# Second mixer: inverse roots by logarithm and exponential, held in PSUM, and the rotation moved forward

**Profile.** One profiled execution on the slowest core, in us unless ns is written; L12 is line 12 of the kernel. 1 busy time (PEld: TensorE's weight loads), 2 busy tenths in 40 slices (PEclk: granted clock), 3 DMA queues, 4 the chain that ended last, 5 costly groups with the idle time before them and its releaser, 6 DMA issues.

```text
span 1290.1 us, 21238 instructions
## 1 busy us (share of the span) xinstructions
PE 1254.8 (97%) x7656; PEld 1070.1 (83%) x7656; DVE 597.9 (46%) x1081; ACT 716.8 (56%) x1096; POOL 715.8 (55%) x335
## 2 busy tenths in 40 slices
PE   5999999999999999999998999999999999999999
PEld 1688668788888888888777658899999987999998
DVE  3424672237444444201167464555543585666621
ACT  3572356336544454322277554777775667877752
POOL 0442234353444444454445033688899874988897
PEclk8999999999999999999999999999999999999999
DMA  9523753741332233533623334555566540655664
GB/s 360 203 97 104 277 198 132 286 168 68 108 103 98 98 103 109 228 114 127 223 86 115 117 144 154 197 197 195 196 212 200 180 144 34 217 198 192 198 208 129
DMA packets 60129, 210.11 MB, mean 163 GB/s; under 512 B 6432, under 2 KB 9760, under 8 KB 59936
## 3 DMA queue, kind: packets, MB, share of 16 engines
q1 hardware_dynamic: 59632, 207.52, 46.7%
q10 hardware_dynamic: 432, 1.70, 0.3%
HBM read 208.15 MB, written 1.05 MB: 162 GB/s over the span
## 4 chain that ended last, share of the span: by engine, by line
PE 73%; POOL 12%; issue 6%; DVE 4%; ACT 2%; DMA 2%; SPq 1%; POOLq 0%; DVEq 0%; ACTq 0%
PE ps L387 52%; POOL wlo L374 12%; PE ps L407 3%; PE ps L525 2%; DMA raw<-wstream 2%; PE ps L408 1%; PE ps L1626 1%; PE ps L1605 1%; PE ps L1221 1%; PE ps L453 1%; PE ps L1209 1%; SPq L347 1%; PE ps L435 1%; PE ps L445 1%; ACT whi L369 1%
## 5 line engine op out<-in xcount | busy, mean ns | idle before, releaser
L374 POOL TENSOR_TENSOR wlo<-raw,whi 128x1024 fp32r<-128x1024 f32 x291 | 687.8, 2383 | 499.9 <-ACT whi L369 499.6
L369 ACT ACTIVATE whi<-raw 128x1024 fp32r<-128x1024 f32 x291 | 306.5, 1056 | 188.2 <-PE ps L387 94.2
L387 PE MATMUL ps<-Hhi_,whi 128*128 128x256 f32 (+1 forms) x1336 | 379.8, 314 | 0.1
L387 PE MATMUL ps<-Hlo_,whi 128*128 128x256 f32 (+1 forms) x1336 | 376.3, 311 | 0.0
L387 PEld LDWEIGHTS ps<-Hhi_,whi 128*128 128x128 f32 x1336 | 255.1, 191 | 16.5 <-issue 4.1
L387 PEld LDWEIGHTS ps<-Hlo_,whi 128*128 128x128 f32 x1336 | 255.1, 191 | 13.6 <-issue 1.4
L387 PE MATMUL ps<-Hhi_,wlo 128*128 128x256 f32 (+1 forms) x1336 | 224.9, 311 | 0.3 <-POOL wlo L374 0.3
L387 PEld LDWEIGHTS ps<-Hhi_,wlo 128*128 128x128 f32 x1336 | 193.8, 191 | 12.9 <-POOL wlo L374 0.5
L829 ACT ACTIVATE u<-ps,par 128x256 f32<-128x256 f32 (+1 forms) x132 | 82.6, 626 | 82.7 <-PE ps L387 78.2
L407 PE MATMUL ps<-hid,whi 128*128 128x512 f32 x352 | 115.8, 383 | 0.2 <-DVE hid L897 0.2
L880 DVE SCALAR_TENSOR_TENSOR u<-ps,par,u 128x255 f32<-128x255 f32 (+1 forms) x132 | 73.2, 555 | 80.8 <-ACT u L829 80.1
(11 more groups left out here) (349 smaller groups left out, 1787.6 us busy)
## 6 DMA issues: line engine op xcount, KB each, us to landing
raw<-wstream SPq DMA_DIRECT2D x367, 512.0 KB, 3.5
Haside_lo<-wstream SPq DMA_DIRECT2D x8, 512.0 KB, 6.4
Haside_hi<-wstream SPq DMA_DIRECT2D x8, 512.0 KB, 9.5
Paside<-wstream SPq DMA_DIRECT2D x4, 512.0 KB, 5.3
XT<-x_t SPq DMA_DIRECT2D x1, 1024.0 KB, 10.4
XT<-ctx_t SPq DMA_DIRECT2D x1, 1024.0 KB, 12.6
memx<-mem_t ACTq DMA_DIRECT2D x1, 1024.0 KB, 5.6
out_t<-XT SPq DMA_DIRECT2D x1, 640.0 KB, 6.4
```

The costliest lines, as they stand in the source:

```text
L369: nc.scalar.activation(whi[:, n % RING, :], raw[:, r % RAWS, :], ACT.Copy).then_inc(S["hi_ready"], 1)
L374: nc.gpsimd.tensor_tensor(wlo[:, r, :], raw[:, r, :], whi[:, n % RING, :].bitcast(F32), ALU.subtract).then_inc(S["lo_ready"], 1)
L387: mm = nc.tensor.matmul(o, a, b, start=start, stop=stop)
```

**Starting point.**

| what | value |
|---|---|
| median of 3 runs | 1292.85 us (1292.79 to 1293.17) |
| profiled execution, its own time | 1292.37 us |
| its span | 1290.1 us |
| busy: TensorE, VectorE, ScalarE, GpSimd | 1254.8, 597.9, 716.8, 715.8 us |
| granted TensorE clock, mean of the span | 0.996 |
| first query up product | 683.64 us |
| first scores | 738.66 us |

**Computes.**

```python
def rmsnorm(x, g):
    xf = x.astype(jnp.float32)
    y = xf * lax.rsqrt(jnp.mean(xf * xf, axis=-1, keepdims=True) + EPS)
    return (y * g.astype(jnp.float32)).astype(x.dtype)

c_q, c_kv, k_pe = jnp.split(h @ w_down, [384, 640], axis=-1)
kv = (rmsnorm(c_kv, kv_lora_norm) @ w_ukv).reshape(B, L, 8, 256)
k_nope, v = kv[..., :128], kv[..., 128:]
k_nope = rmsnorm(k_nope, k_norm[:128])
k_pe = rmsnorm(k_pe, k_norm[128:])[:, :, None, :]
k_pe = apply_axial_rope(k_pe, *rope)          # not for the context tokens
q = split_norm((rmsnorm(c_q, q_lora_norm) @ w_uq).reshape(B, L, 8, 192), q_norm)
q = concatenate([q[..., :128], apply_axial_rope(q[..., 128:], *rope)], axis=-1)
s = einsum('bqhd,bkhd->bhqk', q, k) * 192 ** -0.5     # softmax and p @ v follow
```

**Change tried.** VectorE no longer takes a reciprocal: the latents' roots are made on ScalarE in PSUM as `exp(-0.5 ln(x))`. Normalised latents are written to PSUM; ScalarE makes the high parts of the query latents. The squares of queries move from ScalarE to VectorE. Roots of queries are made in three pairs, those of keys in four pairs, each over its sums in PSUM. The rotary key is rotated after the second up step and the rotary queries after the eighth, not after the thirteenth. The query latents' sums move into the middle of the fifth down tile. Eight products that only kept TensorE running are removed, as is a load of ScalarE's function table ahead of the output projection. The core of the diff, dedented, with removed lines partly left out:

```diff
@@ -1045,7 +1045,8 @@
 def out_act(act, stage, ntok, signal):
     s0 = START[stage]
-    nc.scalar.preload_act_table_set(LN_EXP)
+    if stage != "mo":
+        nc.scalar.preload_act_table_set(LN_EXP)
     def after_residual(m):
         square(act, FOLLOWING[stage], m, ntok, signal)
@@ -1486,9 +1487,9 @@
     name, j, ntok = MLA_SRC[m]
     return kpe[:, :] if name == "kpe" else (ckv if name == "ckv" else cq)[:, j, :]
-def query_root(j):
-    return mrq[:, j, :] if j < 5 else cq[:, 0:2, :].rearrange("p a t -> p (a t)")
+def latent(m):
+    return (ps[:, 4, 0:T], ps[:, 5, 0:T], ps[:, 7, T:TT], ps[:, 7, :], ps[:, 7, :], ps[:, 5, :])[m]
 def down_evict(act, m):
@@ -1527,23 +1528,36 @@
                 nc.tensor.matmul(o, whi[:, n % RING, c], xlo(k), start=False, stop=False)
                 mm = nc.tensor.matmul(o, wlo[:, RAW_OF[n] % RAWS, c], xhi(k), start=False, stop=k == KD - 1)
             mm.then_inc(S["slot_used"], 1)
-        elif m >= 4:
+        elif m == 4:
+            n = START["cq"] + m
+            his, los = tile_products(ps[:, DOWN_BANK[m], 0:ntok], 0, 0, KD, xhi, xlo, True, True)
+            pe.wait_ge(S["hi_ready"], n + 1)
+            for o, c0, width, _, x, start, stop in his:
+                nc.tensor.matmul(o, whi[:, n % RING, c0:c0 + width], x, start=start, stop=stop)
+            down_sums(0)
+            pe.wait_ge(S["lo_ready"], n + 1)
+            for o, c0, width, _, x, start, stop in los:
+                mm = nc.tensor.matmul(o, wlo[:, RAW_OF[n] % RAWS, c0:c0 + width], x, start=start, stop=stop)
+            mm.then_inc(S["slot_used"], 1)
+            mod_turn(pe, 5)
+        elif m == 5:
             column_tile(pe, START["cq"] + m, DOWN_BANK[m], xhi, xlo, ntok)
...
     down_sums(1)
     for s, (n, half) in enumerate(UP):
-        bank = 2 * (s % 2)
+        bank = 2 * ((s + 1) % 2)
         if s == 0:
             pe.wait_ge(S["m_clo"], 3)
+            pe.wait_ge(S["mod_out"], 6)
+        elif s == 1:
             pe.wait_ge(S["m_dn"], 6)
-        elif s == 1:
-            pe.wait_ge(S["mod_out"], 6)
         elif s == 6:
...
             pe.wait_ge(S["m_ev"], s - 1)
+            if s < 8:
+                pe.wait_ge(S["m_qsq"], s - 1)
+            elif s < 12:
+                pe.wait_ge(S["m_ksq"], s - 7)
         his, los = [], []
         if s < 10:
@@ -1565,34 +1579,38 @@
         slot_products(pe, n, 0, his, los, signal=S["m_half"] if half == 0 else None)
         if s == 0:
             down_sums(2)
+        if s == 1:
+            pe.wait_ge(S["m_kpc"], 1)
+            pe.wait_ge(S["late_in"], 16)
+            nc.tensor.matmul(ps[:, 5, 0:T], mlac[:, 0:P], kpe[:, T:TT], start=True, stop=True).then_inc(S["m_sw"], 1)
         if 1 <= s <= 6:
...
             if j == 1:
-                pe.wait_ge(S["m_cstd"], 3)
+                pe.wait_ge(S["m_rot"], 1)
+            if j == 2:
+                pe.wait_ge(S["m_cn"], 6)
+            if j == 3:
+                pe.wait_ge(S["m_clo"], 5)
             if j >= 4:
-                pe.wait_ge(S["m_qlog"], j - 3)
+                pe.wait_ge(S["m_qn"], j - 3)
             nc.tensor.matmul(ps[:, 4 + j % 4, :], ones if j < 4 else blk64, Hf1[:, j, :], start=True, stop=True).then_inc(S["m_qss"], 1)
+        if s == 7:
+            pe.wait_ge(S["m_qn"], 6)
+            for j, x in enumerate((mq[:, 8:10, :], mq[:, 10:12, :])):
+                nc.tensor.matmul(ps[:, 6 + j, :], mlac[:, 0:P], x, start=True, stop=True).then_inc(S["m_sw"], 1)
         if 8 <= s <= 11:
             i = s - 8
             pe.wait_ge(S["m_ksq"], i + 1)
-            if i == 0:
-                pe.wait_ge(S["m_qlog"], 6)
+            if i == 1:
+                pe.wait_ge(S["m_rot"], 2)
             if i >= 2:
-                pe.wait_ge(S["m_klog"], i - 1)
+                pe.wait_ge(S["m_kn"], i - 1)
             for t2 in range(2):
                 mm = nc.tensor.matmul(ps[:, 4 + 2 * (i % 2) + t2, :], ones, Hf1[:, 2 * i + t2, :], start=True, stop=True)
             mm.then_inc(S["m_kss"], 1)
...
     def scores(p, qt):
@@ -1640,7 +1658,7 @@
             mm = nc.tensor.matmul(o, wlo[:, RAW_OF[mo + tile] % RAWS, c], Nhi[:, h, 0:P], start=False, stop=h == MH - 1)
             if h == MH - 1:
                 mm.then_inc(S["slot_used"], 1)
-    keep_running(pe, 7, 4)
+    pe.wait_ge(S["m_kn"], 4)
     mod_products(pe, 1, 8)
     mod_products(pe, 1, 9)
     pe.wait_ge(S["m_rot"], 2)
@@ -1673,7 +1691,9 @@
     def down_std(g):
         m0, cnt, bank, n, ntok = MLA_NORM[g]
         act.wait_ge(S["m_css"], g + 1)
-        std(mrst[:, g, 0:ntok], ps[:, bank, 0:ntok], n).then_inc(S["m_cstd"], 1)
+        root = ps[:, bank, 0:ntok]
+        alink(log_square(root, root, n))
+        inverse_root(root).then_inc(S["m_cstd"], 1)
     for m, (name, j, ntok) in enumerate(MLA_SRC):
         n = START["cq"] + m
         if m >= 3:
@@ -1682,50 +1702,50 @@
         if m == 0:
             act.wait_ge(*normed("mix1"))
         nc.scalar.activation(Hf1[:, m, 0:ntok], mla_dst(m), ACT.Square).then_inc(S["m_csq"], 1)
-        if m >= 1:
+        if m == 2:
+            hi_slot(act, n - 1 + RING)
+        if 2 <= m < 5:
             hi_slot(act, n + RING)
...
             down_std(0)
+            for k in range(3):
+                act.wait_ge(S["m_cn"], k + 1)
+                nc.scalar.activation(cqhi(k), in_turn(latent(k)), ACT.Copy).then_inc(S["m_chi"], 1)
     down_std(1)
+    hi_slot(act, START["cq"] + 5 + RING)
     for s, (n, half) in enumerate(UP):
         up_done(act, s)
-        b = 2 * (s % 2)
+        b = 2 * ((s + 1) % 2)
         if s < 6:
             nc.scalar.activation(mq[:, 2 * s:2 * s + 2, :], ps[:, b:b + 2, 0:T], ACT.Copy).then_inc(S["m_ev"], 1)
...
         elif s < 10:
...
                                  ps[:, b:b + 2, :].rearrange("p t (i a) -> p t a i", a=2), ACT.Copy).then_inc(S["m_ev"], 1)
+        if s == 0:
+            down_std(2)
+            act.wait_ge(S["m_cn"], 5)
+            nc.scalar.activation(kpe[:, :], ps[:, 5, :], ACT.Copy).then_inc(S["m_kpc"], 1)
         if half != 0 and n + RING < START["mo"]:
             hi_slot(act, n + RING)
...
+        if s in (2, 4, 6):
+            j = s - 2
+            act.wait_ge(S["m_qss"], j + 2)
+            roots = ps[:, 4 + j % 4:6 + j % 4, :]
+            log_square(roots, roots, 128 if j < 4 else 64).then_inc(S["m_qlog"], 1)
+            act.wait_ge(S["m_qlog"], j // 2 + 1)
+            inverse_root(roots).then_inc(S["m_qrstd"], 1)
         if 8 <= s <= 11:
             i = s - 8
             act.wait_ge(S["m_kss"], i + 1)
...
+            roots = ps[:, 4 + 2 * (i % 2):6 + 2 * (i % 2), :]
+            log_square(roots, roots, 128).then_inc(S["m_klog"], 1)
+            act.wait_ge(S["m_klog"], i + 1)
+            inverse_root(roots).then_inc(S["m_krstd"], 1)
     def exps(p, qt):
         for e in range(2):
@@ -1760,60 +1780,94 @@
     mod_bias(dve, 5)
     dlink(nc.vector.tensor_scalar(gsc[:, :], par[:, PCOL["g_qn"]:PCOL["g_qn"] + 2], 192.0 ** -0.5, None, ALU.mult))
-    for g, (m0, cnt, bank, n, ntok) in enumerate(MLA_NORM):
+    cos, sin = mlac[:, P:P + T], mlac[:, P + T:P + 2 * T]
+    done = iter(range(1, 7))
+    def latent_norm(m):
+        name, j, ntok = MLA_SRC[m]
+        g = 0 if m < 3 else 1 if m < 5 else 2
         dve.wait_ge(S["m_cstd"], g + 1)
...
+        gain = {"ckv": pc("g_kvl", j), "kpe": pc("g_kr"), "cq": pc("g_ql", j)}[name]
+        nc.vector.scalar_tensor_tensor(latent(m), mla_dst(m), gain, ps[:, MLA_NORM[g][2], 0:ntok], ALU.mult, ALU.mult).then_inc(S["m_cn"], 1)
+        return next(done)
+    def key_split(m, ready):
+        j = m - 3
+        dve.wait_ge(S["m_cn"], ready)
+        nc.vector.tensor_copy(ckvhi[:, j], in_turn(latent(m))).then_inc(S["m_chi"], 1)
+        dve.wait_ge(S["m_chi"], m + 1)
+        nc.vector.tensor_tensor(ckvlo[:, j], in_turn(latent(m)), ckvhi[:, j].bitcast(F32), ALU.subtract).then_inc(S["m_clo"], 1)
+    def query_squares(j):
+        dve.wait_ge(S["m_ev"], j + 1)
+        if j in (0, 3):
+            dve.wait_ge(S["m_css"], j // 3 * 2 + 1)
+        b = 2 * ((j + 1) % 2)
+        nc.vector.tensor_tensor(Hf1[:, j, :].rearrange("p (a t) -> p a t", t=T), ps[:, b:b + 2, 0:T], mq[:, 2 * j:2 * j + 2, :],
+                                ALU.mult).then_inc(S["m_qsq"], 1)
     def query_norm(j):
+        dve.wait_ge(S["m_qrstd"], j // 2 + 1)
         x = mq[:, 2 * j:2 * j + 2, :]
-        nc.vector.scalar_tensor_tensor(x, x, gsc[:, 0:1] if j < 4 else gsc[:, 1:2], query_root(j).rearrange("p (a t) -> p a t", t=T),
-                                       ALU.mult, ALU.mult).then_inc(S["m_qn"], 1)
+        nc.vector.scalar_tensor_tensor(x, x, gsc[:, 0:1] if j < 4 else gsc[:, 1:2],
+                                       ps[:, 4 + j % 4, :].rearrange("p (a t) -> p a t", t=T), ALU.mult, ALU.mult).then_inc(S["m_qn"], 1)
     def key_squares(i):
         dve.wait_ge(S["m_ev"], 7 + i)
         dve.wait_ge(S["m_qss"], min(6, 2 * i + 2))
-        x = kn[:, 2 * i:2 * i + 2, :]
```

(89 more changed lines are left out.)

**Effect.** New time over old: 1.0015, so close to no change.

The changed kernel took 1295.23 us (median of 16 runs, 1293.29 to 1297.93) against 1293.29 us for the kernel before, timed beside it (16 runs, 1292.29 to 1294.25). The ratio is 1.0015, with a 95% interval of 1.0008 to 1.0022: slower, by about 1.9 us (0.15%), while the interval reaches to 0.22%.

A forecast was written before the change was run, and what follows sets the result against it. TensorE was taken to bound the kernel. Terms: 4 us (query-latent wait) + 1.7 (keep-running products) - 0.4 (modulation weights) - 4 (new waits) = 1.3 us won, somewhat more if ScalarE ran earlier; forecast 1291.2 us, range 1288.0 to 1294.2.

The forecast's parts named there:

- a ScalarE earlier than I had laid out: Across the early-rotation stretch: if ScalarE ran ahead of the layout by durations, somewhat more than 1.3 us would be won.
- The wait for the query latents goes: Ahead of the first query product: TensorE's 3.46 us wait and a little semaphore lag vanish, about 4 us won.
- New waits in the query steps: TensorE waits before key swap (1.6 us), second query sums (2.6 us) and query swaps (about 1 us); taken as 4 us.
- The path that I wrote down: Ahead of second query sums: root, normalised rotary key, copy, swap, second key latent's split (two steps, at least 0.67 us each), three 0.42 us rotations.
- The keep-running products: Products of 1.73 us go, less about 0.4 us that TensorE may then wait for modulation weights.
- The swaps only move: TensorE's swaps, 2.15 us, were to change place only, with nothing won or lost.
- The way to the other side that I thought the strongest: ScalarE's in-order waits delay evictions freeing up banks, some 0.5 us over ten steps: 5 us added, about 1296 us.

**Why the prediction was wrong.**

The main cause of the measured outcome is the early rotation of the rotary key, queued in order on VectorE and ScalarE behind work that is not urgent: with that rotation alone put back late the kernel took 1289.49 us, against 1294.62 us for the changed kernel beside it and 1293.44 us for the kernel before. The rest of the change is worth 0.33% (interval 0.20% to 0.45%); this one part costs about 5.1 us and turns the gain into a loss, 1295.23 us against 1293.29 us (0.15%). With the early rotation kept and only VectorE's order altered, so that the key's norm and rotation come ahead of less urgent steps, the kernel took 1290.7 us, which is 3.9 of the 5.1 us.

I had forecast 1291.2 us, a small gain, with a range of 1288.0 to 1294.2 us; the time was 1295.23 us. My terms added up to 1.3 us won, 1291.55 us from the 1292.85 us that I had for the kernel before; the other 0.35 us I allowed for a ScalarE earlier than I had laid out, which no row showed, and ScalarE came late. Point by point:

- **The wait for the query latents goes, about 4 us won.** Right in kind, 0.55 us short: 17.73 us to the first query product became 14.28 us, 3.45 us won. That the PSUM operand keeps VectorE free of GpSimd is seen on the second key latent: its conversion and subtraction, both beside GpSimd splits, took 2.81 and 3.27 us before and 1.07 and 1.11 us after. The Trainium skill, page "SBUF — State Buffer", section "Who interferes with whom", says that a VectorE instruction with two SBUF inputs contends with a GpSimd instruction that reads SBUF, and that one with at most one SBUF input, outside two-port modes, does not. The traces agree for the subtraction, 3.27 us with two SBUF inputs and 1.11 us with one. The conversion has one input in either kernel, so by that rule its 2.81 us from SBUF would need a two-port mode, which no run here tests by itself.
- **What I did not count there.** Behind that wait the kernel before ran its first query step in 3.29 us instead of 2.01 us and the sums after it in 1.49 us instead of 0.86 us, at a granted clock of 0.64 over this stretch, between its two levels of 1.2 and 2.4 GHz. The chain of waits and the busy time by windows of the kernel before (the third figure from the end is TensorE's granted clock):

```profile
683.64 3.29 PE ps L387 x18
686.93 1.49 PE ps L1511 x2
...
683.64:688.43 4.79, 4.79 (x22) 3.93 (x23) 4.69 (x4) 1.37 (x3) 0.00 (x0) 0.64 0.10 16
```

With the wait gone that goes too, 1.91 us in this one profile. With the rotary key's rotation put back late, the six query steps took 17.21 us against 19.13 us, a difference of 1.92 us. So the front part wins some 5.4 us, not 4.
- **New waits in the query steps, taken as 4 us: the step that failed.** I had laid out 1.6 us ahead of the key's swap, 2.6 us ahead of the second query sums and about 1 us ahead of the queries' swaps, which is 5.2 us, and took 4 us all the same, without a reason. They measured 2.01, 2.84 and 1.13 us, 5.98 us. The path that I wrote down named the splitting of the second key latent, but neither that of the first, behind which the rotary key's norm stood on VectorE, nor the second query squares, for which VectorE waited 2.10 us on ScalarE's eviction. ScalarE was the late one: it stood 2.05 us for the rotary key's norm, and its eviction of the second query step came 2.8 us after the products were done. VectorE's two steps that split a key latent took 1.08 and 1.09 us where I had put 0.67 us as the least for each. With 5.98 us in place of 4 us the sum gives a loss of 0.7 us, about 1293.5 us, so the waits alone do not make up the measured time.
- **The granted clock behind the waits, put at nothing.** In the first profile of the changed kernel the second wait was followed by a stretch at a granted clock of 0.50 (1.2 GHz of 2.4) and one at 0.84, and the sums and the step in it took 1.65 us longer than in a stretch without a wait (some 0.25 us of that is not the clock: behind a wait, at a clock of 1.00, such sums took 1.10 and 1.13 us in two other profiles, against 0.86 us). In a second profile of the changed kernel the slow stretch came before the second wait and was hidden by it. Filling the second wait with products that nothing reads kept the clock at 1.00 and left the time where it was (1294.89 against 1294.62 us). So it moves single profiles about and is not the main cause; how often it costs something in the timed runs stays open.
- **The keep-running products, 1.7 us won less 0.4 us for a wait.** Too high: from the end of the last up step to the scores 5.30 us (1.73 + 3.57) became 4.55 us. TensorE waits for the last modulation weights instead, 0.8 us by the trace of the first profile. 0.75 us was won, not 1.3 us.
- **The swaps only move.** Nearly: 2.15 us together before, they took 0.70 us for the key's and 1.98 us for the queries' two, 0.53 us more.
- **The way to the other side that I thought the strongest,** ScalarE's evictions some 0.5 us late at each of ten steps and a time of about 1296 us, was not what happened: TensorE waited at three places of the stretch only, and the one eviction that came clearly late, by 2.8 us, stood ahead of the second wait. That the time came near 1296 us is luck.

The sum with what was measured, changed against before, by stretch: -3.45 us to the first query product, +5.27 us in the query steps, +3.11 us to the first key sums (swaps moved in, and a wait), -3.87 us to the modulation products (swaps moved out, no keep-running products), +0.98 us to the scores. That is +2.04 us in the first profile and +0.81 us in the second; 16 timed runs give +1.9 us, and the ten beside the experiments +1.2 us. Against the 1.3 us that my terms had won, the first profile is off by 3.3 us: 2.0 us by the waits, 1.65 us by the slower products behind the second one, 0.5 us by the swaps and 0.55 us by the end of the stretch, less the 1.4 us that the front part won beyond the 4 us. So two things that I had not counted, the slow stretch that went and the one that came, nearly cancel, and that is luck too.

**What to carry to other kernels.**

A step moved forward is only early if everything ahead of it in the in-order queues of the engines on its path is early too: walk each engine's own order, and put the short step that TensorE waits for ahead of the long ones that it does not. Here the same rotation cost about 5 us with its norm behind the first split and its last steps behind the second, and 1.2 us (1290.7 against 1289.49 us) with each ahead of that split. Where a layout by durations gives a sum of waits, use that sum, and take none of it off without a reason.

**What the runs showed of the hardware.**

- Moving an operand to PSUM took away the stretching beside GpSimd but made one step slower by itself: the conversion of a 128x512 key latent took 0.67 us from SBUF when GpSimd was idle, 2.81 us beside a GpSimd split, and 1.08 and 1.07 us from PSUM, both times beside a split. The Trainium skill, page "VectorE: DVE Perf Modes", section "Why PSUM operands drop a tier", says that a PSUM operand shuts out the mode that uses both SBUF read ports, and that fp32 then runs at the base rate. The traces agree: 1.08 against 0.67 us.
- Of two profiles of the same kernel, TensorE's wait of 2.0 us was followed by products at a granted clock of 0.50 in one and of 1.00 in the other. The lower clock cost little where another wait followed: that wait was then 1.20 us and not 2.84 us.
